# Attention's product with the values: probabilities as moving operand, output by feature, denominators applied at the end

## The chip, the cores and the metric

The kernel runs on one core of a Trainium2 chip. The metric is the device time of one execution, in microseconds. Before the change it is 1692.13 us, the median of three runs (1690.88 to 1695.77).

## The reference, cut to what matters

The model is a two-layer backbone over 512 latent tokens and 256 context tokens with 1024 channels. The change lies in the windowed attention of the first layer: 8 query heads of 64 channels, 2 heads of keys and values, blocks of 128 queries. Each query sees the keys of its own block and of the neighbours (|i-j| <= 128), all 256 context keys, and one learned logit per head (the sink), which counts in the softmax but has no value:

```python
s_loc = jnp.where(valid, einsum('bqhgd,bkhd->bhgqk', qblk, kb) * scale, -inf)
s_ctx = einsum('bqhgd,bkhd->bhgqk', qblk, kc) * scale
p = softmax(concatenate([s_loc, s_ctx, s_sink], axis=-1))
out = einsum('bhgqk,bkhd->bqhgd', p[..., :n_loc], vb) + einsum('bhgqk,bkhd->bqhgd', p[..., n_loc:n_loc + L], vc)
```

Beside it the layer has a recurrent mixer (RWKV-7), a joint output projection and an MLP; the second layer has a convolution mixer and an MLP.

## The kernel before, in words

All activations lie in SBUF by feature: partitions are channels, the free dimension is tokens. The work is a row of blocks (nc.Block), one list of instructions per engine in each, with semaphores between the lists. Between two blocks all engines meet.

The attention has a block of its own, L807 to L1014. Before it comes the input projection (its last TensorE instructions are L542), behind it the four passes of the RWKV part, which begin with transposes (L1115) and 64x64 products (L1140). Beside the attention, ScalarE and GpSimd prepare the first RWKV pass in the same block (first_pair, L851; GpSimd, L817), and SyncE loads two blocks of weights.

The work of the attention is 32 units (L788): 4 pairs of heads i, 4 blocks of queries b, 2 heads h of the pair, in this order. A unit has 128 queries and a key range of n chunks of 128: two of context and two (b = 0 and 3) or three (b = 1 and 2) of latent keys. So 16 units have four chunks and 16 have five, 144 in all. Stages of one unit:

- scores (L909, TensorE): queries of 64 channels as weights, keys as moving operand; 64 rows of the array, queries on PSUM partitions; up to 640 columns in psum[u % 2], two banks.
- maximum (L972, VectorE): band masks added (L979), row maximum (L984), negated and scaled (L986).
- exponentials (L873, ScalarE): exp with the row sum in rs (L881), and exp of the sink in es (L884).
- transposes (L938 to L956, TensorE, mode with all 128 rows and columns): the probabilities chunk by chunk, four into bank 4 + u % 2 and the fifth, if there is one, into bank 6 + u % 2 (L801).
- transposed (L887, ScalarE): copies of these to SBUF, pt[u % 2] (L892, L895).
- products (L925, TensorE): per chunk the transposed probabilities as weights (128x128) and the values as moving operand (64 columns), accumulated into 64 columns of bank 6 + u % 2 (L805). The queries are on the partitions of the result.
- denominator (L989, VectorE): rs + es (L992) and its reciprocal (L993).
- output (L995, VectorE): the product times the reciprocal, into oS by token (L999).

When all units are done, 16 transposes (L964) bring oS into feature order in banks 0 to 3, and four copies (L1014) bring them to attT.

The order on TensorE is written out by hand: in iteration u of L938 come four transposes of unit u, the scores of unit u + 2, a wait for output u - 2, the fifth transpose of unit u, and the products of unit u - 1. Per-unit statistics lie in four columns used in turn (e = u % 4). keep_warm (L170) fills three waits at the start. A float32 matmul is two instruction pairs (weight load and matmul) in the trace, a transpose is one.

K("ident") is the 128x128 identity. A column broadcast to 64 columns and multiplied as weights with the identity gives a matrix in which every row is that column: so the kernel spreads a value per token over 64 partitions in two other places, L572 (in the input projection) and L1709 (behind the RWKV part).

Of the kernel before, what the change touches and what calls it, by code (L numbers as in the profile page):

```python
# [57 lines left out]
def build(nc, A):  # L58
# [719 lines left out]
    with ExitStack() as st:  # L778
# [3 lines left out]
        oS = XM[:].rearrange("p a d g h j -> p (a d g h j)")[:, 0:PAIRS * NQ * P].rearrange("p (a b c) -> p a b c",  # L782
                                                                                          b=NQ, c=P)
        mx, nmx, rs, es, den = (sb(st, n, [P, 4]) for n in ("mx", "nmx", "rs", "es", "den"))
        S = sems(until_rwkv, "s_done", "banded", "max_ready", "exp_ready", "pt_done", "pt_ready", "o_done", "o_ready", "ot_done",
                 "dve_chain")
        s_done, banded, max_ready, exp_ready, pt_done, pt_ready, o_done, o_ready, ot_done, dve_chain = S
# [11 lines left out]
        def transposed_at(u, c):  # L799

            return bank(4 + u % 2, c * P, (c + 1) * P) if c < 4 else bank(6 + u % 2, 0, P)  # L801

        def out_at(u):

            return bank(6 + u % 2, P, P + HD)  # L805

        with nc.Block() as block:  # L807
# [42 lines left out]
            def _(act):  # L850
# [22 lines left out]
                def exponentials(u):  # L873
                    i, b, h = units[u]
                    e = u % 4
# [3 lines left out]
                    if u >= 4:  # L879
                        act.wait_ge(o_ready, u - 3)  # L880
# [27 lines left out]
            def _(pe):  # L908
# [16 lines left out]
                def products(u):  # L925
                    i, b, h = units[u]
                    n, kv = width(u) // P, i // 2
                    pe.wait_ge(pt_ready, u + 1)
                    for c in range(n):
                        g = c if c < 2 else GC + keys(b)[c - 2]  # L930
                        last = nc.tensor.matmul(out_at(u), pt[u % 2][:, c * P:(c + 1) * P],
                                                vtok[:, g, kv * HD:(kv + 1) * HD], start=c == 0, stop=c == n - 1)
                    last.then_inc(o_done, 1)

# [3 lines left out]
                for u in range(NU):  # L938
# [13 lines left out]
                    if u >= 2:  # L952
                        pe.wait_ge(o_ready, u - 1)
                    if n == 5:
                        nc.tensor.transpose(transposed_at(u, 4), pr[u % 2][:, 4 * P:5 * P], K("ident"))\
                            .then_inc(pt_done, 1)  # L956
                    if u >= 1:
                        products(u - 1)
                products(NU - 1)

                pe.wait_ge(o_ready, NU)
                for i in range(PAIRS):
                    for b in range(NQ):
                        last = nc.tensor.transpose(bank(i, b * P, (b + 1) * P), oS[:, i, b, :], K("ident"))  # L964
                    last.then_inc(ot_done, 1)

            @block.vector
            def _(dve):
# [3 lines left out]
                def maximum(u):  # L972
                    i, b, h = units[u]
                    e, t = u % 4, psum[u % 2]
# [14 lines left out]
                def denominator(u):  # L989
                    e = u % 4  # L990
                    dve.wait_ge(exp_ready, 2 * u + 2)
                    link(nc.vector.tensor_scalar(den[:, e:e + 1], rs[:, e:e + 1], es[:, e:e + 1], None, ADD))  # L992
                    link(nc.vector.reciprocal(den[:, e:e + 1], den[:, e:e + 1]))  # L993

                def output(u):  # L995
                    i, b, h = units[u]
                    e = u % 4
                    dve.wait_ge(o_done, u + 1)
                    nc.vector.tensor_scalar(oS[:, i, b, h * HD:(h + 1) * HD], out_at(u), den[:, e:e + 1], None,  # L999
                                            MUL).then_inc(o_ready, 1)  # L1000
# [4 lines left out]
                for u in range(NU):  # L1005
                    denominator(u)
                    if u + 2 < NU:
# [1537 lines left out]
```

## Time and profile before

| What | us |
|---|---|
| Median of three runs | 1692.13 |
| The profiled execution, its own time | 1693.48 |
| Its span in the trace | 1691.7 |
| TensorE busy, 93% of the span | 1577.7 |
| VectorE busy | 709.5 |
| ScalarE busy | 565.7 |
| GpSimd busy | 862.2 |
| The attention block, first score to last copy | 233.7 to 332.9 |

The profile shows one execution. PE is TensorE's matmul, PEld its weight load, DVE VectorE, ACT ScalarE, POOL GpSimd, SP SyncE; L931 is line 931 of the kernel. In a shape, 128*64 is the part of TensorE's array in use (rows*columns), 128x512 the moving operand. A row of a timeline merges neighbouring instructions of one kind, so its length is from the first one's start to the last one's end; the distance between the starts of two rows tells how long the engine's list took. Matmuls overlap, so the bars of two neighbours do as well.

### The profile page before, as it was taken

The page shows a single profiled execution, that of the slowest core. Times are in us where ns is not written, and L with a number is a line of the kernel's source. Part 1 is how long each engine was busy: PE and PEld are TensorE (multiplying, and loading weights), DVE is VectorE, ACT ScalarE, POOL GpSimd, SP SyncE. Part 2 cuts the span into 40 slices and gives each one's busy share as a digit, 9 for nine tenths or more (in the row PEclk, how much of TensorE's full clock was granted, in tenths as well). Part 3 has the DMA queues.
Part 4 walks back from the last instruction along what each step waited for, and adds up shares of the span by engine and source line. Part 5 has one row for each costly group of instructions (what it writes and reads, how often), then busy time and mean ns, then how long its engine had stood idle before and what let it go on. Part 6 is the DMA issues. An engine that isn't in the chain of part 4 may idle for free. (4 is left out here: it accounts for less than half of the span.)

```text
span 1691.7 us, 35349 instructions
## 1 busy us (share of the span) xinstructions
PE 1577.7 (93%) x15550; PEld 1295.6 (77%) x15550; DVE 709.5 (42%) x1113; ACT 565.7 (33%) x811; POOL 862.2 (51%) x404
## 2 busy tenths in 40 slices
PE   4899999988888889999999999999989999999996
PEld 2688868767676777878888888878867788888885
DVE  1433256657676764673121212660295611112135
ACT  3523256533434332333231413233222422222230
POOL 0532204096958570546878788844442544444441
PEclk9999899978999999999999999989989999999998
DMA  7322001022313131224444433312221222222221
GB/s 322 129 75 84 1 1 50 2 102 71 117 46 127 39 118 59 75 75 152 147 149 150 148 136 140 123 50 100 99 99 50 75 100 100 100 100 99 97 77 50
DMA packets 23625, 162.26 MB, mean 96 GB/s; under 512 B 2625, under 2 KB 3265, under 8 KB 4801
## 3 DMA queue, kind: packets, MB, share of 16 engines
q1 hardware_dynamic: 21904, 154.09, 25.9%
q10 hardware_dynamic: 1584, 6.13, 0.9%
q8 instruction: 114, 1.87, 0.4%
q14 instruction: 23, 0.18, 0.0%
HBM read 157.71 MB, written 2.10 MB: 94 GB/s over the span
## 5 line engine op out<-in xcount | busy, mean ns | idle before, releaser
L215 POOL TENSOR_TENSOR v<-raw,v 128x1024 fp32r<-128x1024 f32 x154 | 372.7, 2442 | 378.2 <-ACT v L209 378.2
L232 PE MATMUL bank<-hm,v 128*128 128x512 f32 x1680 | 382.3, 389 | 0.0
L232 PEld LDWEIGHTS bank<-hm,v 128*128 128x128 f32 x1680 | 315.3, 188 | 65.5
L232 PE MATMUL bank<-hid,v 128*128 128x512 f32 x1536 | 350.3, 389 | 0.0
L232 PEld LDWEIGHTS bank<-hid,v 128*128 128x128 f32 x1536 | 288.1, 188 | 59.7
L209 ACT ACTIVATE v<-raw 128x2048 fp32r<-128x2048 f32 x77 | 147.5, 1915 | 399.7 <-PE bank L232 385.6
L2363 DVE TENSOR_TENSOR bank<-bank,rl 128x512 f32<-128x512 f32 x64 | 44.7, 699 | 254.6 <-ACT rl L2334 254.6
L1069 POOL TENSOR_TENSOR raw<-raw,cs 128x2048 f32<-128x2048 f32 x24 | 86.6, 3609 | 110.7 <-issue 64.5
L215 POOL TENSOR_TENSOR w<-raw,w 128x1024 fp32r<-128x1024 f32 x20 | 49.3, 2487 | 132.9 <-ACT w L209 132.9
L542 PE MATMUL bank<-h,w 128*128 128x512 f32 x600 | 109.7, 345 | 0.0
L542 PEld LDWEIGHTS bank<-h,w 128*128 128x128 f32 x600 | 94.0, 191 | 15.1 <-issue 1.1
L2377 DVE TENSOR_TENSOR yb<-bank,yb 128x512 f32<-128x512 f32 x47 | 32.5, 692 | 173.2 <-PE bank L232 173.2
L1073 POOL TENSOR_TENSOR raw<-raw 128x1024 f32<-128x1024 f32 (+1 forms) x48 | 98.4, 2051 | 3.8
L1953 PE MATMUL bank<-hm,v 128*128 128x512 f32 x288 | 69.1, 398 | 7.5 <-DVE hm L2128 6.5
L1953 PEld LDWEIGHTS bank<-hm,v 128*128 128x128 f32 x288 | 54.1, 191 | 24.4 <-issue 8.0
L2334 ACT ACTIVATE rl<-bank 128x512 f32<-128x512 f32 x64 | 37.5, 586 | 85.1 <-PE bank L232 66.1
L2265 POOL TENSOR_TENSOR mprod<-mraw,cs 128x2048 f32<-128x2048 f32 x16 | 57.8, 3615 | 12.3 <-DMA mraw<-wm_in 12.2
L1436 ACT ACTIVATE XM<-bank 128x384 f32<-128x384 f32 x80 | 35.6, 488 | 66.9 <-PE bank L1205 66.0
L726 DVE TENSOR_TENSOR nb<-pad 128x770 f32<-128x770 f32 (+1 forms) x15 | 14.1, 943 | 99.4 <-ACT pad L684 99.1
L1192 PEld LDWEIGHTS bank<-xres 64*64 64x64 f32 x1920 | 36.2, 147 | 25.3 <-issue 13.2
L1192 PE MATMUL bank<-xres 64*64 64x64 f32 x1920 | 42.1, 235 | 14.4 <-DVE xres L1567 6.2
L232 PE MATMUL bank<-hc,v 128*128 128x512 f32 x192 | 48.1, 411 | 7.8 <-DVE hc L2438 7.4
(393 smaller groups left out, 2427.4 us busy)
## 6 DMA issues: line engine op xcount, KB each, us to landing
raw<-w_in SPq DMA_DIRECT2D x119, 1024.0 KB, 4.9
mraw<-wm_in SPq DMA_DIRECT2D x16, 1024.0 KB, 4.9
raw<-wm_in SPq DMA_DIRECT2D x3, 1024.0 KB, 16.5
xres<-x_in ACTq DMA_DIRECT2D x1, 2048.0 KB, 9.1
yb<-wm_in SPq DMA_DIRECT2D x2, 1024.0 KB, 19.9
mixed_in<-wm_in SPq DMA_DIRECT2D x2, 1024.0 KB, 23.4
xres<-x_in SPq DMA_DIRECT2D x1, 2048.0 KB, 8.1
out_T<-xres ACTq DMA_DIRECT2D x8, 256.0 KB, 2.0
```

The costliest lines, as they stand in the source:

```text
L209: nc.scalar.activation(W[0][n % 2][:], raw[n % 2][:], ACT.Copy).then_inc(hi_ready[n % 2], 1)
L215: i = nc.gpsimd.tensor_tensor(W[1][n % 2][:, k:k + 4], raw[n % 2][:, k:k + 4], W[0][n % 2][:, k:k + 4].bitcast(F32), SUB)
L232: last = nc.tensor.matmul(bank(b(s, m), 0, hi - lo), W[w][s][:, k, m * P:(m + 1) * P], H[h][:, k, lo:hi], start=(k == 0 and w == h == 0), ...
L542: last = nc.tensor.matmul(acc(n, m, lo, hi), W[w][s][:, k, m * P:(m + 1) * P], hT[e][:, k, lo:hi], start=k == w == e == 0, stop=(k == KT - ...
L1069: nc.gpsimd.tensor_tensor(r[:], r[:], cs[:, :, 0].unsqueeze(2).to_broadcast([P, KT, 256]), MUL)\
L1073: nc.gpsimd.tensor_tensor(r[:, 0:w, :], r[:, 0:w, :], r[:, w:2 * w, :], ADD).then_inc(mprod_ready, 1)
L1192: last = nc.tensor.matmul(bank(2 * d + e, g * Q, (g + 1) * Q)[half(q)], LT[half(e), d, g, q, :], X[half(e), d, g, q, :], start=True, stop= ...
L1436: nc.scalar.activation(XT[:, d, 3 * b:3 * b + 3].rearrange("p g e j -> p (g e j)"), bank(4 + b, 0, 384), ACT.Copy).then_inc(xt_ready, 1)
L1953: i = nc.tensor.matmul(bank(2 * s + m), W[w][s][:, k, m * P:(m + 1) * P], h[e][:, k, :], start=k == w == e == 0, stop=(k == KT - 1 and w = ...
L2265: nc.gpsimd.tensor_tensor(mprod[:], mraw[:], cs[:, :, 0].unsqueeze(2).to_broadcast([P, KT, 256]), MUL).then_inc(mprod_ready, 1)
L2334: nc.scalar.activation(rl[t % 2][:], bank(2 * (n % 2) + m), ACT.Relu)\
L2363: nc.vector.tensor_tensor(sq[t % 2], bank(2 * (n % 2) + m), rl[t % 2][:], MUL)\
```

## The change

The products change operands. The values (64 columns) are the weights and the transposed probabilities (128 columns) the moving operand; the result is 64 features by 128 queries. It is accumulated in bank 6: query block b at columns 128 b, head h on partitions 64 h on. One bank thus gathers the eight units of a pair, undivided. The fifth chunk's transposes go to bank 7, in halves, and wait for the copy of the unit before.

rs and es have a column for each unit. VectorE no longer divides unit by unit. For each pair it adds eight columns, takes eight reciprocals and copies bank 6 to attT; this is done behind the maximum of unit 8 i + 10, for the last pair behind the loop. TensorE waits for that copy before the next pair's first product. A new function spread brings the reciprocals of a pair by eight matmuls (a column of den broadcast to 64, the identity as moving operand) onto the partitions of the features, into bank i; two of these come before the last unit's products and two after. VectorE multiplies attT by each bank at the end. The 16 transposes, the four copies behind them and oS are gone.

```diff
-        oS = XM[:].rearrange("p a d g h j -> p (a d g h j)")[:, 0:PAIRS * NQ * P].rearrange("p (a b c) -> p a b c",
-                                                                                          b=NQ, c=P)
-        mx, nmx, rs, es, den = (sb(st, n, [P, 4]) for n in ("mx", "nmx", "rs", "es", "den"))
-        S = sems(until_rwkv, "s_done", "banded", "max_ready", "exp_ready", "pt_done", "pt_ready", "o_done", "o_ready", "ot_done",
-                 "dve_chain")
-        s_done, banded, max_ready, exp_ready, pt_done, pt_ready, o_done, o_ready, ot_done, dve_chain = S
+        mx, nmx, rs, es, den = (sb(st, n, [P, 8 * PAIRS]) for n in ("mx", "nmx", "rs", "es", "den"))
+        S = sems(until_rwkv, "s_done", "banded", "max_ready", "exp_ready", "pt_done", "pt_ready", "o_done", "o_ready",
+                 "den_ready", "den_spread", "att_scaled", "dve_chain")
+        (s_done, banded, max_ready, exp_ready, pt_done, pt_ready, o_done, o_ready, den_ready, den_spread, att_scaled,
+         dve_chain) = S
...
-            return bank(4 + u % 2, c * P, (c + 1) * P) if c < 4 else bank(6 + u % 2, 0, P)
+            return bank(4 + u % 2, c * P, (c + 1) * P) if c < 4 else bank(7, u % 2 * P, (u % 2 + 1) * P)
 
         def out_at(u):
 
-            return bank(6 + u % 2, P, P + HD)
+            i, b, h = units[u]
+            return bank(6, b * P, (b + 1) * P)[h * HD:(h + 1) * HD]
...
-                    e = u % 4
+                    e = u
                     act.wait_ge(max_ready, u + 1)
                     if u >= 2:
                         act.wait_ge(pt_done, u - 1)
-                    if u >= 4:
-                        act.wait_ge(o_ready, u - 3)
...
+                    if i and b == h == 0:
+                        pe.wait_ge(o_ready, i)
                     for c in range(n):
                         g = c if c < 2 else GC + keys(b)[c - 2]
-                        last = nc.tensor.matmul(out_at(u), pt[u % 2][:, c * P:(c + 1) * P],
-                                                vtok[:, g, kv * HD:(kv + 1) * HD], start=c == 0, stop=c == n - 1)
+                        last = nc.tensor.matmul(out_at(u), vtok[:, g, kv * HD:(kv + 1) * HD],
+                                                pt[u % 2][:, c * P:(c + 1) * P], start=c == 0, stop=c == n - 1)
                     last.then_inc(o_done, 1)
+
+                def spread(i):
+
+                    pe.wait_ge(den_ready, 2 * i + 2)
+                    for b in range(NQ):
+                        for h in range(2):
+                            u = units.index((i, b, h))
+                            last = nc.tensor.matmul(bank(i, b * P, (b + 1) * P)[h * HD:(h + 1) * HD],
+                                                    den[:, u:u + 1].to_broadcast([P, HD]), K("ident"), start=True,
+                                                    stop=True)
+                    last.then_inc(den_spread, 1)
...
-                    if u >= 2:
-                        pe.wait_ge(o_ready, u - 1)
                     if n == 5:
+                        if u:
+                            pe.wait_ge(pt_ready, u)
                         nc.tensor.transpose(transposed_at(u, 4), pr[u % 2][:, 4 * P:5 * P], K("ident"))\
                             .then_inc(pt_done, 1)
                     if u >= 1:
                         products(u - 1)
+                for i in range(2):
+                    spread(i)
                 products(NU - 1)
-
-                pe.wait_ge(o_ready, NU)
-                for i in range(PAIRS):
-                    for b in range(NQ):
-                        last = nc.tensor.transpose(bank(i, b * P, (b + 1) * P), oS[:, i, b, :], K("ident"))
...
-                    last.then_inc(ot_done, 1)
+                for i in range(2, PAIRS):
+                    spread(i)
...
-                def denominator(u):
-                    e = u % 4
-                    dve.wait_ge(exp_ready, 2 * u + 2)
-                    link(nc.vector.tensor_scalar(den[:, e:e + 1], rs[:, e:e + 1], es[:, e:e + 1], None, ADD))
-                    link(nc.vector.reciprocal(den[:, e:e + 1], den[:, e:e + 1]))
-
-                def output(u):
-                    i, b, h = units[u]
-                    e = u % 4
-                    dve.wait_ge(o_done, u + 1)
-                    nc.vector.tensor_scalar(oS[:, i, b, h * HD:(h + 1) * HD], out_at(u), den[:, e:e + 1], None,
-                                            MUL).then_inc(o_ready, 1)
+                def output(i):
+
+                    us = slice(8 * i, 8 * i + 8)
+                    dve.wait_ge(exp_ready, 16 * i + 16)
+                    nc.vector.tensor_tensor(den[:, us], rs[:, us], es[:, us], ADD).then_inc(den_ready, 1)
+                    dve.wait_ge(den_ready, 2 * i + 1)
+                    nc.vector.reciprocal(den[:, us], den[:, us]).then_inc(den_ready, 1)
+                    dve.wait_ge(o_done, 8 * i + 8)
+                    nc.vector.tensor_copy(attT[:, i, :], bank(6)).then_inc(o_ready, 1)
 
                 maximum(0)
                 maximum(1)
                 nc.vector.tensor_scalar(oka[:], R("ka"), -1.0, 1.0, MUL, ADD).then_inc(ones_ready, 1)
-                for u in range(NU):
-                    denominator(u)
-                    if u + 2 < NU:
-                        maximum(u + 2)
-                    if u >= 1:
-                        output(u - 1)
-                output(NU - 1)
+                for u in range(2, NU):
+                    maximum(u)
+                    if u % 8 == 2 and u > 2:
+                        output(u // 8 - 1)
+                output(PAIRS - 1)
                 for i in range(PAIRS):
-                    dve.wait_ge(ot_done, i + 1)
-                    nc.vector.tensor_copy(attT[:, i, :], bank(i))
+                    dve.wait_ge(den_spread, i + 1)
+                    dve.wait_ge(o_ready, i + 1)
+                    nc.vector.tensor_tensor(attT[:, i, :], attT[:, i, :], bank(i), MUL).then_inc(att_scaled, 1)
```

## Rows read from the trace of the kernel before

**Rows 1.** The page: TensorE's share, and a costly VectorE group with a PSUM operand.

```profile
PE 1577.7 (93%) x15550; PEld 1295.6 (77%) x15550; DVE 709.5 (42%) x1113; ACT 565.7 (33%) x811; POOL 862.2 (51%) x404
...
L2363 DVE TENSOR_TENSOR bank<-bank,rl 128x512 f32<-128x512 f32 x64 | 44.7, 699 | 254.6 <-ACT rl L2334 254.6
```

**Rows 2.** Windows: stretch, its length, busy us by engine, granted clock, DMA.

```profile
243.80:327.30 83.50, 83.50 (x553) 68.61 (x552) 54.67 (x191) 52.98 (x140) 21.35 (x15) 1.00 0.07 26
333.20:430.00 96.80, 84.04 (x2476) 68.03 (x2480) 62.67 (x60) 35.40 (x58) 77.83 (x39) 0.86 0.24 81
684.20:689.40 5.20, 5.20 (x50) 5.20 (x52) 3.07 (x5) 1.50 (x2) 0.00 (x0) 0.50 0.00 0
```

**Rows 3.** Waits, 246 to 330: who waited for whom, us, times, longest.

```profile
ACT AM L881 <- DVE nmx L986: 22.2, 25, 1.6
...
PEld bank L931 <- DVE XM L999: 0.4, 2, 0.2
```

**Rows 4.** Timeline of an iteration: start, us, engine, line.

```profile
274.70 0.61 PE L946 MATMUL bank<-cst,AM 128*128 128x128 f32 x4
...
275.24 0.70 PE L916 MATMUL bank<-xres,yb 64*128 64x256 f32 x2
...
275.78 0.59 PE L919 MATMUL bank<-xres,yb 64*128 64x256 f32 x2
...
276.30 0.33 PE L955 MATMUL bank<-cst,AM 128*128 128x128 f32 x1
...
276.46 1.23 PE L931 MATMUL bank<-xres,AM 128*128 128x64 f32 x10
276.48 0.30 DVE L979 TENSOR_TENSOR bank<-bank,att_buf 128x128 f32<-128x128 f32 x1 [0.71 <-PE bank L919]
...
277.53 0.60 PE L946 MATMUL bank<-cst,AM 128*128 128x128 f32 x4
...
277.78 0.69 ACT L881 ACTIVATE AM<-bank,nmx 128x512 f32<-128x512 f32 x1 [0.35 <-DVE nmx L986]
```

**Rows 5.** Groups by form, 246 to 330: busy us, mean ns, idle before them.

```profile
L931 PEld LDWEIGHTS bank<-xres,AM 128*128 128x128 f32 x280 | 34.5, 195 | 3.1 <-issue 2.0 <-DVE XM L999 0.4
...
L946 PE MATMUL bank<-cst,AM 128*128 128x128 f32 x120 | 18.2, 274 | 0.0
...
L999 DVE TENSOR_SCALAR XM<-bank,den 128x64 f32<-128x64 f32 x31 | 8.7, 279 | 2.7 <-PE bank L931 2.7
...
L992 DVE TENSOR_SCALAR den<-rs,es 128x1 f32<-128x1 f32 x29 | 5.9, 205 | 0.0
...
L993 DVE RECIPROCAL den<-den 128x1 f32<-128x1 f32 x30 | 4.9, 164 | 1.0
```

**Rows 6.** Timeline of TensorE, where weights of 64 columns are used.

```profile
198.84 2.84 PE L572 MATMUL bank<-cst,kinv 128*64 128x128 f32 x48
201.61 1.56 PE L542 MATMUL bank<-h,w 128*128 128x512 f32 x7
...
684.11 6.32 PE L1709 MATMUL bank<-cst,ginv 128*64 128x128 f32 x64 [0.77 <-DVE ginv L1756]
```

**Rows 7.** Timeline of TensorE, an iteration without a fifth transpose.

```profile
284.70 1.10 PE L931 MATMUL bank<-xres,AM 128*128 128x64 f32 x8
285.65 0.61 PE L946 MATMUL bank<-cst,AM 128*128 128x128 f32 x4
```

**Rows 8.** Timeline, the end of the attention block.

```profile
326.70 0.61 PE L946 MATMUL bank<-cst,AM 128*128 128x128 f32 x4
...
327.31 2.00 PE L931 MATMUL bank<-xres,AM 128*128 128x64 f32 x16
...
329.69 1.97 PE L964 MATMUL bank<-cst,XM 128*128 128x128 f32 x16 [0.38 <-DVE XM L999]
330.38 2.48 DVE L1014 COPY yb<-bank 128x512 f32<-128x512 f32 x4 [0.75 <-PE bank L964]
333.17 0.75 DVE L1650 SCALAR_TENSOR_TENSOR bs<-bs,prm,yb 128x512 f32<-128x512 f32 x1 [0.30 <-PEq L807]
```

More of the change, by code:

```diff
@@ L973, in maximum @@
                     i, b, h = units[u]
-                    e, t = u % 4, psum[u % 2]
+                    e, t = u, psum[u % 2]
                     dve.wait_ge(s_done, u + 1)
```

## The prediction

> **What bounds the kernel now.** I read the page first: TensorE is busy for 93% of the span [rows 1], so the question is whether the attention block is TensorE's as well. The window table says yes: in the 83.5 us from 243.8 to 327.3 TensorE is busy for 83.50, VectorE for 54.67 and ScalarE for 52.98, at a granted clock of 1.00 [rows 2]. A busy bar can hide a wait, so I then read the waits: from 246 to 330 the others wait for VectorE's maximum (ScalarE, 22.2 us) but TensorE's products wait for VectorE's scaled outputs 0.4 us in all [rows 3]. Last, the timeline of one iteration shows the bars of TensorE back to back, and the slack of the loop through the other engines: the scores of a unit let VectorE start at 276.48, its exponential starts at 277.78 and lasts 0.69, so it is there at 278.5, and its transposes come two iterations on, after 280.2 (one iteration is 277.53 − 274.70 = 2.83 us) [rows 4]. That is 1.7 us of slack. So the loop lasts as long as TensorE's own list of instructions, and VectorE's savings are worth nothing in it.
>
> **Reading the list of instructions.** A float32 matmul is two instructions; a transpose is one. Four transposes last 0.61 us together and one alone 0.274 [rows 4, 5], so one follows the other after (0.61 − 0.27)/3 = 0.11. But from the first transpose to the first score (64-row operands after 128-row ones) it is 275.24 − 274.70 = 0.54, and 4 × 0.11 is only 0.44: 0.10 is lost. The first two score instructions take 275.78 − 275.24 = 0.54, though an instruction of 256 columns costs 0.21 (two last 0.59 with 0.38 each): another 0.11. The way back costs the same: 276.30 − 275.78 = 0.52 for 2 × 0.21, and the transpose after it takes 0.16 in place of 0.11. None of these gaps has a semaphore that was late. I read them as one thing: when the part of the array in use changes, the old stream must end (0.09 to 0.10), and the next weights load uncovered (0.05 for a transpose, 0.10 for 128 columns of float32). The same stands where the array goes from all columns to a half: 24 matmuls of 128x64 weights against 128 columns, in alternating halves, take 201.61 − 198.84 = 2.77 us [rows 6], which is 24 × 0.109 = 2.62 for the pairs (each half repeats after 0.109) and 0.15 for the two changes at the ends as just priced (0.05 load, 0.09 drain).
>
> **Part 1, the products.** Before: 128x128 weights, 64 moving columns, 144 chunks, 288 instructions. Ten take 277.53 − 276.46 = 1.07 us [rows 4]; eight take 285.65 − 284.70 = 0.95 behind a change of tile [rows 7]. That is 0.11 each, set by the weight load, since 64 moving columns are half of what the 128 of rows 6 need. After: the load halves, the moving columns double. The nearest row is rows 6, the same shape: 0.109. Bounds: 0.055 if the instructions of one half could follow each other as those of two halves do, 0.16 if the load of one half isn't covered. I take 0.109, for in rows 6 each half by itself repeats at that step with its load covered. The gain is 0.002 to 0.003 us × 288 = 0.7 at most, in the sums below.
>
> **Part 2, the changes of tile, which the diff adds without naming them.** The products now use half of the array's columns; the transposes before and after them use all. An iteration with a fifth transpose (16 of 31) went, from that transpose to the next unit's first, 277.53 − 276.30 = 1.23 us. It becomes 0.16 + 0.09 (drain) + 0.05 (load) + 10 × 0.109 + 0.09 (drain) = 1.48, and the next transpose pays 0.05: +0.30. An iteration without one already changed tile between scores and products; its eight instructions go from 0.95 to 0.05 + 8 × 0.109 + 0.09 = 1.01, and 0.05 for the next transpose: +0.11. Only 14 of these 15 go on into a transpose. Sum: 16 × 0.30 + 14 × 0.11 = **+6.3 us**. Bounds: 0 for the 46 new changes, if half the columns are no other mode (the sum is then −0.7), and 0.20 each (0.10 drain, 0.10 load), about +9. The rows at both ends of rows 6 are the same pair of shapes, so I take their 0.14 to 0.15.
>
> **Part 3, VectorE.** Removed: 32 times 279 + 205 + 164 ns [rows 5] = 20.7 us. Hidden behind TensorE, so 0; were VectorE the bound it would be 20.7 less. Added: an add, a reciprocal and a copy of bank 6 per pair, three of them in the loop, where TensorE's first product of the next pair waits for the copy. The copy stands behind the maximum of the unit in between: 277.78 − 276.48 = 1.30 from its scores [rows 4], about 0.3 more for two bands and 640 columns, then 0.20 + 0.16 for the sum and the reciprocal [rows 5] and some 0.65 for the copy (four take 2.48, [rows 8]): 2.7 with the hops. TensorE meanwhile has eight product instructions, four transposes and six score instructions: 1.01 + 0.59 + 1.3 = 2.9, and the start of the 2.7 lies 0.2 to 0.3 behind. Nearly a tie: I take 0.1 each, **+0.3 us**, bounds 0 and 1.5. Queued behind the copy on VectorE is only the next maximum, whose scores end at the same time. The wait on the tokens' copy before the fifth transpose is for a copy that ended an iteration ago: 0. The two waits for scaled outputs that go (0.4 us) are inside part 4.
>
> **Part 4, the tail.** Before: transposes at 326.70, products of units 30 and 31 from 327.31, a wait, 16 transposes from 329.69, four copies from 330.38, which end at 332.86; the next block starts at 333.17 [rows 8]. After, from 326.70: transposes and change 0.53; products of unit 30, 0.05 + 8 × 0.109 = 0.92; spreads of pairs 0 and 1, 16 pairs of instructions × 0.109 = 1.75; products of unit 31, 0.87. Issued by 330.77, done by 330.95. VectorE's copy starts at 331.0, then four multiplications with 128x512 from PSUM (0.70 each [rows 1], some 0.64 apart as the four copies are 0.62 apart): 331.0 + 0.62 + 3 × 0.64 + 0.70 = 334.2. TensorE's last two spreads end at 330.77 + 1.75 + 0.2 = 332.7, beside it. **+1.4 us** over 332.86. Bounds: +0.5 and +2.5, if the multiplications or hops are off by a third.
>
> **Sum.** 6.3 + 0.3 + 1.4 = +8.0 us, all ahead of a block boundary that every engine passes, so nothing behind it hides any. The profiled execution took 1693.48 (span 1691.7 and 1.8 around it), so its like would be 1701.5; it lies 1.35 over the median 1692.13, so the median becomes 1700.1. About 0.3% (5 us) is what a measurement here can tell from no change.
>
> **Rivals.**
> 1. *Not slower: the load halves and the products with it.* For it: the products of before are bound by a load of 128 columns. If the step became 0.055 the 255 or so steps that follow another product would give back 14 us: 1700.1 − 14 = 1686. It decides below a step of 0.109 − 8/255 = 0.078. Against it: rows 6, where a half never repeats under 0.109. Chance 0.04.
> 2. *No change of mode.* Half the columns costs no drain: −0.7 + 0.3 + 1.4 = +1.0, 1693. Against it: both ends of rows 6 and [rows 4]. A part of it (only one direction pays, or the drain is shorter than in the neighbouring rows) would give +3 to +5. Chance 0.12.
> 3. *Loads uncovered in one half.* 255 × 0.05 = 12.8 more: 1713. In rows 6 consecutive matmuls alternate halves; in the products all ten are in one. Against it: in rows 6 each half's own loads fall under its own stream. Chance 0.05. The Trainium skill, page "TensorE: Matmul & The Clock Gate", section on packing small matmuls ("The mechanism"), says that a weight load overlaps running matmuls only when their row groups differ; by that rule this rival would hold. The trace disagrees already for full tiles: ten products, all in the same rows, go at 0.11 each though a load's bar is 0.195 long [rows 5].
> 4. *The clock.* TensorE was granted 1.00 throughout the block and 0.86 in the 96.8 us after it [rows 2]. At the lower of its two levels (1.2 GHz, 0.50 granted [rows 2]) 32 matmuls of the spread's shape took 6.32 us [rows 6], 0.20 a pair. With 46 more drains a stretch of the block could be granted 1.2 GHz, or the half-speed stretches behind it could move: each 5 us at half speed costs some 2.5. Likely +12 to +15 in all: 1706. Chance 0.09; the same effect could take 2 or 3 us off, which widens the range downwards.
>
> **How the numbers follow.** Forecast 0.70, rivals 0.04, 0.12, 0.05, 0.09. Its own range is 1697.5 to 1704: parts 2 to 4 with their nearer bounds and a median that moves by 1 to 2. To leave out no more than 2 in 10 it takes in the upper half of rival 2 and the lower half of rival 4: 1696 to 1706. Faster: rival 1 and a little noise, 0.05. Same: rival 2 and the forecast's low edge, 0.16. Slower: 0.79.
>
> **What would show it.** The product line has 128*64 tiles, a step of 0.11 within a unit, 0.20 from its last instruction to the next transpose and 0.16 for that one; TensorE shows 0.2 us "issue" gaps in its weight loads on both sides of the products. An iteration with a fifth transpose takes 3.13 in place of 2.83. VectorE's busy time in the loop falls by some 20 us with no gain. The next block starts near 341. The forecast is wrong if the 2.83 stays (rival 2), if the product step is not 0.11 (1 or 3), or if the clock of the block is under 1.00 (4).

## The result, and the profile after

The changed kernel takes 1703.88 us in the median of 19 runs (1695.57 to 1708.55), the kernel before 1686.21 in 19 (1680.85 to 1698.68): the ratio is 1.009, with a 95% interval of 1.0073 to 1.0107. That is 12 to 18 us more, 15 by the ratio (the medians differ by 17.7). The three runs known at the prediction (median 1692.13) lay high in the kernel before's own scatter.

The page of the changed kernel, which answers to [rows 1]:

```profile
span 1701.0 us, 35324 instructions
...
PE 1584.4 (93%) x15598; PEld 1293.8 (76%) x15598; DVE 696.8 (41%) x1029; ACT 565.3 (33%) x811; POOL 862.6 (51%) x404
```

TensorE has 6.7 us more and VectorE 12.7 less than in the profile of before. The time went the way of TensorE. Windows of the changed kernel (stretch, length, busy us of PE, PEld, DVE, ACT, POOL, granted clock, DMA share, GB/s), from the transposes of unit 2 to those of unit 31, answer to [rows 2]:

```profile
251.50:338.30 86.80, 86.80 (x537) 66.28 (x535) 41.43 (x109) 51.18 (x136) 21.34 (x15) 1.00 0.08 25
```

TensorE again leaves no gap, at full clock, but the stretch is 86.8 us long where the kernel before needs 80.2 for the same units. In a second profile of the kernel before (first of the experiments) it is this window:

```profile
243.80:324.10 80.30, 80.30 (x538) 66.61 (x537) 52.32 (x182) 51.45 (x138) 21.36 (x15) 1.00 0.08 28
```

VectorE's busy time falls from 52.32 to 41.43 and buys nothing.

One iteration with a fifth transpose, as in [rows 4], in the timeline of the changed kernel (start, length of the row, engine, line; L957 the transposes, L914 to L919 the scores, L966 the fifth transpose, L931 the products):

```profile
282.05 0.66 PE L957 MATMUL bank<-cst,AM 128*128 128x128 f32 x4
282.63 0.70 PE L914 MATMUL bank<-xres,yb 64*128 64x256 f32 x2
283.17 0.59 PE L917 MATMUL bank<-xres,yb 64*128 64x256 f32 x2
283.69 0.33 PE L966 MATMUL bank<-cst,AM 128*128 128x128 f32 x1
283.95 1.30 PE L931 MATMUL bank<-AM,xres 128*64 128x128 f32 x10
285.19 0.66 PE L957 MATMUL bank<-cst,AM 128*128 128x128 f32 x4
```

Read the starts. From the fifth transpose to the first product it is now 0.26 (before 0.16), from there to the next unit's transpose 1.24 (before 1.07), and the four transposes last 0.66 in place of 0.61. The iteration takes 285.19 − 282.05 = 3.14 us where it took 2.83. The weight loads of the same stretch say where the engine stood still:

```profile
283.69 0.14 PEld L966 LDWEIGHTS bank<-cst,AM 128*128 128x128 f32 x1 [0.33 <-issue]
283.95 1.06 PEld L931 LDWEIGHTS bank<-AM,xres 128*64 128x64 f32 x10
285.19 0.42 PEld L957 LDWEIGHTS bank<-cst,AM 128*128 128x128 f32 x4 [0.17 <-issue]
```

The load of the transposes after the products now starts 0.17 late, with nothing to wait for in any semaphore ("issue"). In the kernel before the transposes follow the products at the products' own step, 0.11.

The end of the block, as in [rows 8]:

```profile
338.32 0.66 PE L957 MATMUL bank<-cst,AM 128*128 128x128 f32 x4
...
342.49 0.69 DVE L1006 COPY yb<-bank 128x512 f32<-128x512 f32 x1 [4.68 <-PE bank L931]
343.10 2.47 DVE L1019 TENSOR_TENSOR yb<-yb,bank 128x512 f32<-128x512 f32 x4
345.89 0.75 DVE L1655 SCALAR_TENSOR_TENSOR bs<-bs,prm,yb 128x512 f32<-128x512 f32 x1 [0.32 <-PEq L807]
```

From the last unit's transposes to the last multiplication it is 345.57 − 338.32 = 7.25 us, before 332.86 − 326.70 = 6.16. VectorE's five operations in a row end the block.

Set stage against stage (TensorE's starts in the two profiles), the block is longer by 6.64 us between the transposes of unit 2 and of unit 31 (86.81 against 80.17), by 1.09 from there to the first RWKV instruction, and by 0.12 ahead of unit 2 (by the second profile of each): **7.85 us**. The changed kernel's own start of the block lies 3.2 us later and has 3.4 us of half clock in it, which cost 1.7 (5.40 in place of 3.70 for the first keep_warm); the code explains neither. So half of the 15 us is where it was expected, and the experiments had to look for the other half.

### The profile page after: what moved, and what is told of

The parts are those of the page before. It is cut to its first block and busy times, and to the rows that moved or that the text cites. A ratio compares the mean times of both kernels' runs of the same rounds, so it can differ in the third digit from the quotient of the medians.

```text
span 1701.0 us, 35324 instructions
## 1 busy us (share of the span) xinstructions
PE 1584.4 (93%) x15598; PEld 1293.8 (76%) x15598; DVE 696.8 (41%) x1029; ACT 565.3 (33%) x811; POOL 862.6 (51%) x404
## 5 line engine op out<-in xcount | busy, mean ns | idle before, releaser
L726 DVE TENSOR_TENSOR nb<-pad 128x770 f32<-128x770 f32 (+1 forms) x15 | 14.2, 943 | 98.9 <-ACT pad L684 98.5
```

## Experiments

Ratios are to the kernel before, run beside the others on the same chip, with 95% intervals; the table's rows come in three groups of four, each on a chip of its own. "Rest" is the change of the total, (ratio − 1) × 1687, less the change of the attention block read from the profile (from the first score to the first RWKV transpose, at full clock). The clock is the mean of the granted clock over all runs of a kernel; the kernel before has 0.9705, 0.9706 and 0.9726 (11, 24 and 23 runs) beside the three groups.

| Kernel | block, us | ratio | total, us | rest, us | clock (runs) |
|---|---|---|---|---|---|
| changed, second time | +7.9 | 1.0088 [1.0057, 1.0119] | +14.8 | +7.0 | 0.9652 (6) |
| before, against itself | 0 | 0.9981 [0.9946, 1.0015] | −3.2 | −3.2 | 0.9700 (6) |
| full values | +3.1 | 1.0045 [1.0009, 1.0082] | +7.6 | +4.5 | 0.9680 (6) |
| fifth first | +5.4 | 1.0077 [1.0041, 1.0113] | +13.0 | +7.6 | 0.9668 (6) |
| before, more drains | +10.4 | 1.0099 [1.0062, 1.0136] | +16.7 | +6.3 | 0.9668 (6) |
| before, wide | +1.4 | 1.0007 [0.9981, 1.0033] | +1.2 | −0.2 | 0.9705 (12) |
| before, padded keys | −10.2 | 0.9917 [0.9886, 0.9947] | −14.0 | −3.8 | 0.9726 (7) |
| all full | −5.2 | 1.0009 [0.9987, 1.0030] | +1.5 | +6.7 | 0.9667 (12) |
| before, 4 matmuls of delay | +3.4 | 1.0047 [1.0025, 1.0069] | +7.9 | +4.5 | 0.9681 (12) |
| before, 8 of delay | +6.9 | 1.0043 [1.0020, 1.0066] | +7.3 | +0.4 | 0.9721 (12) |
| before, 18 of delay | +15.5 | 1.0151 [1.0112, 1.0191] | +25.5 | +10.0 | 0.9658 (6) |
| changed, 2.3 meant of delay | +12.5 | 1.0104 [1.0067, 1.0141] | +17.5 | +5.0 | 0.9663 (6) |

### The two kernels again

> The kernel before, unchanged, against itself. It tells what this comparison can see and gives a second profile of the kernel before. Every theory expects a ratio within 0.3% of 1. Theory A (the change costs only what its changes of tile and its tail put on TensorE's list, about 8 us): the iterations repeat at 2.82 us with and 2.76 us without a fifth transpose, and the total scatters with the stretches at half clock. Theory B (the change also brings a lower clock): the half-clock stretches of this kernel sum to clearly less than those of the changed kernel.

> The changed kernel, unchanged, a second profile. Theory A: 8 us over the kernel before (ratio 1.005), iterations of 3.14 and 2.88 us. Theory B: 12 to 18 us over it (1.007 to 1.011), of which 8 in the attention block as before and the rest in half-clock stretches in or behind the block.

The comparison repeats: 1.0088. The unchanged kernel against itself gives 0.9981, and by the intervals an entry of "rest" is uncertain by 5 to 7 us with 6 or 7 runs and by some 4 with 12. Of the rests between −4 and 5 only that of 4 matmuls of delay is larger than its own uncertainty. The block takes 99.66 us in both profiles of before and 107.5 in both of the changed kernel, to 0.1 apart from the half clock at one start. The clock differs: 0.9700 against 0.9652. Two executions of the same kernel before differ by 12.8 us in span (1691.7 and 1678.9), and 7.5 of it lies in the 350 us of the RWKV part (from its first transpose to L1709), which has 45.8 us of half clock in the one and 14.2 in the other.

### No change of tile in the products

```diff
-                        last = nc.tensor.matmul(out_at(u), vtok[:, g, kv * HD:(kv + 1) * HD],
-                                                pt[u % 2][:, c * P:(c + 1) * P], start=c == 0, stop=c == n - 1)
+                        at = HD + kv * P - h * HD
+                        last = nc.tensor.matmul(out_at(u), vz[:, g, at:at + P], pt[u % 2][:, c * P:(c + 1) * P],
+                                                start=c == 0 and h == 0, stop=c == n - 1 and h == 1)
```

(vz holds zeros around the values of both key heads; out_at is all 128 rows of bank 6.)

> The changed kernel with the values padded by zeros to 128 columns, so that the products use the whole array and no change of tile comes with them; both heads add into the same 128 rows. GpSimd builds the padded values at the start of the block. Theory A: the iterations go back to 2.83 and 2.76 us, the block ends 6.5 us earlier than in the changed kernel, ratio to the kernel before 1.001. Theory B: the same, and the clock's part goes as well, 1.000 to 1.002. Rival (the products cost more because 128 columns move through for each chunk, not because of tiles): the iterations stay at 3.14.

The iterations go to 2.87 and 2.80, most of the way from 3.14 and 2.88 to 2.82 and 2.76, with the same 128 columns moving. So the changes of tile are what the loop pays for most. The 0.04 to 0.05 that stay were not expected: the product after a change or a transpose used to be followed by the next after 0.06, as its 64 columns are quickly through, and 128 columns take 0.11. One iteration took 3.30, with TensorE's only wait in the loop:

```profile
PE bank L940 <- ACT AM L896: 0.5, 1, 0.5
```

Two things were late there, and ScalarE's copy of the transposes (L896) ended last, at 273.92; VectorE's copy of bank 6 (L1015) had ended at 273.81. The block is 4.8 us shorter than the changed kernel's where 6.5 was expected, since the loop still lasts 1.7 us longer than before (81.83 against 80.17) and the tail 0.35 longer than in the changed kernel. In this tail the spreads, with half the columns, stand between products with all; that this is what makes it longer was not tested. The ratio, 1.0045, does not exclude the 1.001 that was expected.

### One change of tile less

```diff
                     if u + 2 < NU:
                         scores(u + 2)
                     if n == 5:
                         if u:
                             pe.wait_ge(pt_ready, u)
                         nc.tensor.transpose(transposed_at(u, 4), pr[u % 2][:, 4 * P:5 * P], K("ident"))\
                             .then_inc(pt_done, 1)
```

(the "if n == 5" part moves ahead of the scores)

> The changed kernel with the fifth transpose directly behind the four others, ahead of the scores. That takes away one change of tile in each of the 16 iterations that have a fifth transpose: each 0.15 us shorter (3.14 to 2.99), 2.4 us in all. If the fifth transpose waits there for the copy of the unit before, ScalarE being late, the gain is less and TensorE shows the wait. Ratio to the kernel before 1.004 by theory A, 1.006 to 1.009 by theory B.

Timeline of TensorE in this kernel, where L964 is the fifth transpose:

```profile
278.77 0.66 PE L957 MATMUL bank<-cst,AM 128*128 128x128 f32 x4
279.27 0.27 PE L964 MATMUL bank<-cst,AM 128*128 128x128 f32 x1
279.47 0.70 PE L914 MATMUL bank<-xres,yb 64*128 64x256 f32 x2
280.01 0.59 PE L917 MATMUL bank<-xres,yb 64*128 64x256 f32 x2
280.53 1.31 PE L931 MATMUL bank<-AM,xres 128*64 128x128 f32 x10
281.76 0.66 PE L957 MATMUL bank<-cst,AM 128*128 128x128 f32 x4
```

The fifth transpose has its bare length of 0.27 again (0.33 where it follows a change), and the iteration takes 281.76 − 278.77 = 2.99, 0.15 less than 3.14 as expected. The block is 2.4 shorter. The price of a change of tile, 0.15, is confirmed by taking one away. The total does not tell the two kernels apart (1.0077 and 1.0088, each uncertain by over 0.003).

### Changes of tile in the kernel before, and twice the columns

```diff
                     if u >= 1:
                         products(u - 1)
+                        nc.tensor.matmul(bank(5 - u % 2, 0, 1)[0:HD], K("ident", 0, HD), K("ident", 0, 1), start=True,
+                                         stop=True)
```

> The kernel before with one small matmul (64 weight columns, one moving column, result unused) behind the products of every iteration, so that the array changes to half its columns and back 31 times. Priced by the rows: two drains of 0.09, uncovered loads of 0.05 and 0.05, the matmul itself 0.06 to 0.1, in all 0.30 to 0.35 for each iteration, 9 to 11 us for the block. Theory A (the total moves by the list and no more): ratio to the kernel before 1.006. Theory B (changes of tile also lower the clock granted elsewhere): the mean granted clock of its runs falls from 0.970 to about 0.966 as in the changed kernel, and the ratio is 1.009 or more. Rival C (the clock follows the columns streamed or the length of the block, not the changes): the clock stays at 0.970.

```profile
279.73 1.17 PE L931 MATMUL bank<-xres,AM 128*128 128x64 f32 x9
280.83 0.28 PE L959 MATMUL bank<-cst 128*64 128x1 f32 x2
281.04 0.66 PE L946 MATMUL bank<-cst,AM 128*128 128x128 f32 x4
```

A matmul with one moving column makes the iteration 3.17 in place of 2.82: +0.35, the upper end of what was expected; some 0.1 of it, by an estimate, is the matmul itself. The mean clock is lower, 0.9668 against 0.9706, as theory B wants, but that is 1.5 standard errors, and theory B was not yet tested against length: this block is also 10.4 us longer.

```diff
-                                                vtok[:, g, kv * HD:(kv + 1) * HD], start=c == 0, stop=c == n - 1)
+                                                vtok[:, g, :], start=c == 0, stop=c == n - 1)
```

> The kernel before with 128 moving columns in the products (the values of both key heads, one half of the result unused), the whole array in use as before. It tells what twice the moving columns cost without a change of tile. Theory A: the step of the products is bound by the load of 128 columns, 0.112, and streaming 128 columns takes 0.109, so the iterations stay at 2.82 and 2.76 within 0.02 and the ratio is 1.000. Rival (the columns cost 0.05 each): iterations of 3.3, ratio 1.009. Theory C expects a clock other than 0.970.

The iterations go to 2.87, not to 3.3, though by more than the 0.02 allowed for: doubling the moving columns costs 0.05 for an iteration and nothing for the clock. That is the same 2.87 as with full values, so the 0.05 belongs to the 128 columns in both. The products' new moving operand is thus nearly free; what costs is that the new shape uses half the array.

### No change of tile at all

```diff
-                    r = slice(h * HD, (h + 1) * HD)
+                    r = slice(0, P)
...
-                    kd = key_rot if i // 2 == h else key_swap
+                    kd = keys_of[i // 2, h]
```

(keys_of are four copies of the keys with one half of the rows times zero, made by four GpSimd multiplications at the end of the input projection)

> The kernel before with the keys padded by zeros to 128 rows (GpSimd makes four masked copies at the end of the input projection, where it was idle), so that the scores use the whole array too and the loop has no change of tile left. Expected by the price of a change: 0.09 + 0.10 on the way to the scores and 0.09 + 0.05 on the way back, 0.33 for each iteration, 2.82 to 2.49 us, some 10 us in all, ratio 0.994. Rival: with 0.33 less on TensorE the loop over VectorE and ScalarE becomes the bound (VectorE is busy 2.2 us in an iteration of 2.8), TensorE shows waits for exponentials, and the gain is under 5 us.

```profile
274.32 0.60 PE L926 MATMUL bank<-xres,yb 128*128 128x256 f32 x2
274.76 0.59 PE L929 MATMUL bank<-xres,yb 128*128 128x256 f32 x2
275.19 1.22 PE L941 MATMUL bank<-xres,AM 128*128 128x64 f32 x10
276.25 0.61 PE L956 MATMUL bank<-cst,AM 128*128 128x128 f32 x4
```

Two instructions of scores now take 0.43 to 0.44 wherever they stand; the 0.54 and 0.52 of [rows 4] are gone. Iterations take 2.48 and 2.37 in place of 2.82 and 2.76, 10.04 us over 29 of them, and the ratio is 0.9917 (0.994 was expected, just inside the interval). **This kernel beats both**: the same 64 rows of useful work as before, padded so that the array keeps its mode. VectorE did not become the bound.

> The changed kernel with padded values and padded keys, and VectorE's first two multiplications ahead of the last copy. No change of tile in the loop, VectorE relieved of the per-unit denominators, tail 1.3 us shorter than in the changed kernel. Expected: iterations of 2.5 and 2.43 us, the block 91 to 92 us long against 99.7 before and 107.5 in the changed kernel, ratio 0.995 to the kernel before. If VectorE bounds the loop of the kernel with padded keys alone, this one should be the faster of the two; if not, that one, for its shorter tail.

Waits of this kernel from 250 to 318 (who waited for whom: us, times, longest):

```profile
PE bank L950 <- DVE yb L1034: 2.3, 3, 1.8
ACT AM L906 <- PE bank L985: 2.2, 7, 0.4
PEld bank L950 <- ACT AM L906: 2.0, 1, 2.0
```

Its iterations take 2.53 and 2.42, as the padded values add 0.05; but one took 4.47 and two 2.89, where the first product of a pair (L950) waits for VectorE's copy of bank 6 (L1034): 3.0 us in all, about what the block is longer than expected (94.5 against 91 to 92). With a faster TensorE the gathering of a pair in one bank is a wait, of 0.5 for an iteration in two cases. The third case has one thing more. Lines of VectorE (DVE) and GpSimd (POOL) ahead of the wait:

```profile
260.26 3.44 POOL L850 TENSOR_TENSOR bt<-bt,Pn 128x1536 f32<-128x1536 f32 x1
261.99 1.74 DVE L1027 TENSOR_TENSOR den<-rs,es 128x8 f32<-128x8 f32 x1
263.88 0.64 DVE L1034 COPY yb<-bank 128x512 f32<-128x512 f32 x1
264.67 1.13 PE L950 MATMUL bank<-AM,XM 128*128 128x128 f32 x8 [1.82 <-DVE yb L1034]
```

The sum of eight denominators, 0.16 us for the last three pairs, took 1.74 for the first, and ended at 263.73, 0.03 after GpSimd's operation. In all six profiles of the changed kernel and its variants this first sum overlaps the same GpSimd operation and ends 0.02 to 0.03 us after it, whether it takes 0.24, 0.33, 0.34, 0.76 or 1.74 us. So it was held up by what GpSimd did beside it, and how long it takes depends on when it comes. The order of the last multiplications helped, it seems: the tail is 7.68 against 8.17 in the kernel with padded values alone. The block is 5.2 us shorter than before, as the timeline says, yet the total is 1.0009, no change. The clock of its runs is 0.9667 (3.2 standard errors under 0.9706) although its loop has no change of tile. So theory B was in doubt: the list is shorter and the changes of tile are fewer than in the kernel before, and the clock is as low as in the changed kernel.

### Length alone

The last four kernels add nothing but matmuls of the full array in front of the first transposes.

```diff
-                keep_warm(4, bank(6))
+                keep_warm(8, bank(6))
```

(8 with four more; 12 and 22 for the two longer ones; in the changed kernel 9 and one of 256 columns)

> The kernel before with four more full-array matmuls that only pass time at the start of the attention block, 1.7 us at full clock; nothing else differs. Theory D (the clock granted to the RWKV part depends on the instant at which it starts, so the length of the block in front counts and not what is in it): the mean granted clock of the runs falls from 0.970 to 0.967 or less and the ratio to the kernel before is about 1.004. Theory B (changes of tile lower the clock) and theory A: the clock stays at 0.970 and the ratio is 1.001.

> The same with eight such matmuls, 3.4 us, a delay chosen from the instants at which the clock changes in the profiles so that the RWKV part should meet them as it does in the kernel before. Theory D: clock 0.970 as in the kernel before, ratio 1.002, so below that of the kernel with half of this delay. Any theory in which the clock falls with the length of the block expects it lower than with 1.7 us.

> The same with eighteen such matmuls, 7.7 us, so that the attention block is as long as that of the changed kernel (107.4 us) without one more change of tile. Theory D: clock near 0.966 and ratio 1.008 to 1.009, the whole of what the change cost. Theory B and theory A: clock 0.970 and ratio 1.0046.

> The changed kernel with 2.3 us of such matmuls at the start of the block, so that its RWKV part starts 10.2 us later than in the kernel before, which by theory D meets the clock's changes as that one does. Theory D: clock 0.970, ratio 1.006, so no slower than the changed kernel without the delay (1.009) although its list is 2.3 us longer. Theories A and B: the clock of the changed kernel, 0.966, and 2.3 us more, ratio 1.010.

I had mis-sized the delay. One such matmul takes 0.85 us, twice what I took, as the row of the kernel with eight more shows, 24 instructions in 10.57:

```profile
232.19 10.57 PE L174 MATMUL bank<-cst 128*128 128x512 f32 x24
242.60 0.60 PE L946 MATMUL bank<-cst,AM 128*128 128x128 f32 x4
```

The delays are 3.4, 6.9, 15.5 and 4.7 us, and the expectations' numbers for particular lengths do not apply. What the runs still tell apart: the first three kernels have the changes of tile of the kernel before, not one more, and with 3.4 us of delay the clock falls from 0.9726 to 0.9681 and 4.5 us come on top of the delay; with 15.5 it falls to 0.9658 and 10 come on top. So changes of tile are not needed to lower the clock. Whether it is the time that passes or the full-array work that fills it, these runs don't separate. But with 6.9 us, twice the smaller delay, the clock is 0.9721 (0.004 above the smaller delay's, 2.6 standard errors) and the rest is 0.4. The two rests, 4.5 and 0.4, are each uncertain by some 4, so the clock alone speaks here, against a rule by which more length means a lower clock. The kernels with 3.4 and 6.9 us more have the same total, 1.0047 and 1.0043. The changed kernel with 4.7 us of delay has 1.0104 and the same low clock, 0.9663.

Windows over the first 350 us of the RWKV part, where the instructions are the same in every kernel (columns as above; the clock is the third number from the end), one execution each. Before, second profile:

```profile
330.70:680.70 350.00, 296.88 (x9492) 247.14 (x9493) 232.26 (x305) 128.99 (x209) 236.80 (x119) 0.98 0.25 85
```

The changed kernel, first profile:

```profile
346.10:696.10 350.00, 298.63 (x9422) 249.24 (x9422) 225.52 (x297) 126.41 (x207) 234.82 (x117) 0.95 0.25 85
```

Padded keys, all full, before with 8 and with 18 matmuls of delay:

```profile
321.20:671.20 350.00, 298.15 (x9492) 248.78 (x9493) 234.23 (x305) 128.93 (x209) 236.70 (x119) 0.98 0.25 85
```

```profile
325.70:675.70 350.00, 296.31 (x9406) 243.87 (x9406) 227.78 (x295) 125.62 (x205) 232.79 (x117) 0.95 0.24 83
```

```profile
337.60:687.60 350.00, 297.91 (x9493) 249.16 (x9494) 230.53 (x306) 129.16 (x209) 237.12 (x119) 0.97 0.25 85
```

```profile
347.00:697.00 350.00, 300.53 (x9392) 247.08 (x9392) 222.11 (x293) 125.60 (x205) 231.39 (x117) 0.93 0.24 82
```

Beside the clock, read the counts. In the same 350 us TensorE gets 9492 instructions done at 0.98 and 9392 at 0.93. The kernels whose runs have a rest of about 0 or less (before, wide, padded keys, 8 of delay) are those with 0.97 to 0.98 here; those with a rest of 6 to 10 have 0.92 to 0.96. The first profile of the kernel before, though, is an exception within a kernel: it had 45.8 us of half clock in this part. The kernel before meets the low clock in some executions, the changed one in all six profiles of it and of its variants (34 to 38 us of half clock, and 55 with the delay). All five of these kernels also have a low mean clock, 0.9652 to 0.9680, with blocks from 5.2 us shorter to 12.5 us longer than before. So a cause in the changed kernel other than the instant at which the RWKV part starts is not excluded.

The traces can also be cut at the same instruction in place of the same time: from the first RWKV transpose to L1709 (L1714 in the changed kernel), 9420 instructions of TensorE, and from there to the end, 4350. First the kernel before, then the changed one, second profile of each:

```profile
330.70:673.90 343.20, 290.11 (x9420) 240.84 (x9420) 227.00 (x297) 126.34 (x207) 235.42 (x117) 0.98 0.25 87
673.90:1678.90 1005.00, 971.74 (x4350) 800.12 (x4350) 345.12 (x495) 294.00 (x319) 544.56 (x242) 0.98 0.30 104
338.80:687.00 348.20, 298.33 (x9420) 248.44 (x9420) 224.06 (x297) 126.24 (x207) 235.44 (x117) 0.95 0.25 86
687.00:1698.10 1011.10, 977.77 (x4350) 805.90 (x4350) 344.73 (x495) 293.99 (x319) 544.36 (x241) 0.97 0.30 103
```

Over the 14 profiles the first stretch lasts 342 to 357 us and has 14 to 60 us of half clock; a straight line through them gives 0.32 us more for each us at half clock, with 2 us of scatter left. The second lasts 1005 to 1012 us with 49 to 63 us of half clock, and less half of that it is 979.6 to 981.1 in all 14. So behind the block the time follows the half clock, and not in the RWKV part alone. The stretch ahead of the block does not: it lasts 231 to 237 us, the most where it has the least half clock (10 us), which makes a run's mean clock a blurred measure. The missing 7 us are not to be seen in these profiles: behind the block the changed kernel takes 1354.9 and 1359.3 us in its two, the kernel before 1358.3 and 1348.2.

## Why the prediction was right, and where it was short

**The list of TensorE: right.** Every step held. The products' step is 0.109 (10 × 0.109 + 0.05 + 0.09 = 1.23 predicted, 1.24 measured), the iteration with a fifth transpose 3.13 predicted and 3.14 measured, the one without 2.87 and 2.88. Part 2's 6.3 us came out as 6.64 for the loop from unit 2 on. Rivals 1 to 3 fell: no product step of 0.055, no change of tile for nothing, and no uncovered loads (ten loads and matmuls in the same rows and the same half in 1.24 us). The Trainium skill, page "TensorE: Matmul & The Clock Gate", section "The mechanism", says that a weight load overlaps running matmuls only when their row groups differ; the changed kernel's products, ten in the same rows at a step of 0.109, show the opposite.

**VectorE: right that it is worth nothing, wrong in two sizes.** Its busy time in the loop fell by 10.9 us, not some 20. The 20.7 of part 3 count 32 units, of which 28 lie in the stretch (18.1), and leave out the three copies and four pairs of small operations that come in (3.5); and the bars of neighbouring operations overlap, by 5.5 us before and 1.8 after, so a sum of means overstates by another 3.7. The wait for the copy of bank 6, priced at 0.1 three times, was 0: the iterations in question take 2.88 like their neighbours. That it was a near tie is shown by the kernel with padded values, where that copy ended 0.11 ahead of the one that TensorE did wait for, and by the one with everything at full array, where the wait for it was 1.8 once. The prediction did not reckon with the sum being held up beside GpSimd; in the changed kernel that cost VectorE 0.17 us and TensorE nothing.

**The tail: nearly right.** +1.4 predicted, +1.1 measured. The copy began at 342.49, 4.2 after the last transposes (I had 4.3), and five operations took 3.08.

**The block: 8.0 predicted, 7.85 measured. The total: 8.0 predicted, 15 measured.** The step that failed is the one behind the sum, that all of it lies ahead of a boundary and so the total moves by the same. Nothing behind the block hides time, but the time outside the block is not the same in both kernels: the total moves by some 7 us more than the block. The clock term, put at nothing in the sum, is the one that goes with it: the mean clock is 0.9665 in the changed kernel's 19 runs against 0.9705 in 11 of the kernel before, and the block itself has its full clock in the second profile. The clock was rival 4, with its price about right (12 to 15 us in all), but with a chance of 0.09. Of its two ways the one for which there is evidence is that half-speed stretches behind the block move; the reason it gave, more drains, is not needed, since kernels with delay alone have the low clock too, and whether drains add to it is not separated.

That the time lies in the range, 1703.9 under 1706, is luck. The three runs from which I started had a median 6 us above the later one, and the range counted from the later median would have ended at 1700.

**What stays open.** Which starts of the RWKV part meet the low clock, and how much of the 7 us is the clock. Over all runs, fitted with an offset for each kernel, a clock lower by 0.001 goes with 0.7 to 0.9 us, so the 0.004 to 0.005 of the changed kernel go with 3 to 4 of the 7; the rest is within what the comparison leaves uncertain, or lies in where the half clock falls. Why the changed kernel has the lower clock stays open as well: the instant at which the RWKV part starts, the work ahead of it and something else in the changed kernel are all left. A changed kernel with its clock restored by a delay was meant and not shown, since the delay came out twice as long.

## What to carry to other kernels

Before a matmul gets a new shape, write down which rows and columns of the array its neighbours on TensorE use. On this chip, in this kernel, every change between full and half array costs 0.14 to 0.20 us (read as a drain and an uncovered load), more than doubling the moving columns of ten matmuls (0.05); padding an operand with zeros so that the mode stays the same was worth 10 us in one 100 us block. And when an engine has slack in the chain of waits, don't count what it is relieved of: in the changed kernel 10.9 us less of VectorE in the loop bought nothing.

Take as base not one execution or three: the kernel before alone scatters over 18 us, in part by the clock granted in stretches that nobody changed. Compare the edited stretch in the profile (here good to 0.2 us), and treat the total as that plus a term of several us, of either sign, for where the later parts fall.

## What the hardware showed that I had not expected

The same instructions, in the same order, 350 us long, ran at a granted clock of 0.98 in one execution of the kernel before and 0.94 in another. Totals do not follow the block: a delay of 3.4 us cost 8 and one of 6.9 us cost 7 (each ± 4), a block made 5.2 us shorter (all full) gained nothing (± 4), and one made 10.2 shorter (padded keys) gained 14 (± 5).

A sum of 128x8 elements on VectorE, 0.16 us by itself, took up to 1.74 us, until an operation of GpSimd's beside it had ended.

A float32 matmul of 512 moving columns takes 0.85 us at full clock, four times the 0.22 of 128 columns with its two instructions, so it can be read off any row with its count (24 in 10.57, 8 in 3.70); I had not done so before I set the delays.
